# The width-3 convolution of a hybrid decoder trunk, moved from TensorE's diagonal matmuls to ScalarE and VectorE

**Trace summary.** One profiled execution on the slowest core, in us unless ns is written; L12 is line 12 of the kernel. 1 busy time (PEld: TensorE's weight loads), 2 busy tenths in 40 slices (PEclk: granted clock), 3 DMA queues, 4 the chain that ended last, 5 costly groups with the idle time before them and its releaser, 6 DMA issues.

```text
span 2486.0 us, 43358 instructions; the slowest of 8 cores (2475.0 to 2486.0 us)
## 1 busy us (share of the span) xinstructions
PE 2375.2 (96%) x15887; PEld 1414.0 (57%) x15888; DVE 903.2 (36%) x1729; ACT 1042.3 (42%) x1986; POOL 246.8 (10%) x471
## 2 busy tenths in 40 slices
PE   3999999999999899999999999999999999999997
PEld 1555555565767555556565555655555666555564
DVE  1165430326530215451133553031656205365412
ACT  3543541454252454263264344244526316443521
POOL 1111011011111010011010001101000101101000
PEclk9999999999999999999999999999999999999999
DMA  9888576879777995367565466586545745745642
GB/s 172 154 139 133 85 111 90 139 122 161 127 120 114 201 177 89 53 104 117 81 103 97 69 102 100 83 176 149 105 71 85 131 73 98 119 80 90 105 79 75
DMA packets 79755, 278.59 MB, mean 112 GB/s; under 512 B 9600, under 2 KB 11904, under 8 KB 79360
## 3 DMA queue, kind: packets, MB, share of 16 engines
q0 software_dynamic: 67248, 244.38, 61.2%
q1 hardware_dynamic: 12304, 31.43, 4.6%
HBM read 510.42 MB, written 13.65 MB: 211 GB/s over the span
## 4 chain that ended last, share of the span: by engine, by line
PE 83%; DMA 5%; DVE 4%; ACT 3%; issue 3%; SPq 0%; POOL 0%; DVEq 0%; ACTq 0%; POOLq 0%
PE pall L546 83%; DMA wslot<-w_ada 2%; DMA bigB<-xin 1%; DVE bigB L986 1%; DVE bigA L986 1%; DMA wslot<-w_ff 1%; ACT regB L928 1%; DMA xB<-xin 1%; DVE tmp L986 1%; ACT regA L928 0%; DVE xB L986 0%; DVE xA L986 0%; ACT pall L902 0%; DMA xA<-xin 0%; DVE regB L986 0%
## 5 line engine op out<-in xcount | busy, mean ns | idle before, releaser
L546 PE MATMUL pall<-regB,wslot 128*128 128x384 bf16 x3888 | 668.2, 326 | 9.7 <-ACT regB L928 8.5
L546 PE MATMUL pall<-regA,wslot 128*128 128x384 bf16 (+4 forms) x3887 | 642.0, 319 | 6.4 <-ACT regA L928 5.2
L546 PEld LDWEIGHTS pall<-regB,wslot 128*128 128x128 bf16 x3888 | 376.5, 98 | 265.8 <-issue 25.8
L546 PEld LDWEIGHTS pall<-regA,wslot 128*128 128x128 bf16 x3888 | 374.3, 98 | 235.2 <-issue 28.8
L546 PE MATMUL pall<-bigB,wslot 128*128 128x384 bf16 (+1 forms) x2752 | 464.1, 323 | 3.0 <-DVE bigB L986 3.0
L546 PE MATMUL pall<-bigA,wslot 128*128 128x384 bf16 (+1 forms) x2688 | 438.9, 318 | 7.9 <-DMA wslot<-w_ff 4.8
L546 PEld LDWEIGHTS pall<-bigB,wslot 128*128 128x128 bf16 (+1 forms) x2752 | 262.5, 98 | 176.0 <-issue 6.4
L546 PEld LDWEIGHTS pall<-bigA,wslot 128*128 128x128 bf16 x2688 | 262.2, 98 | 162.1 <-issue 15.2
L869 ACT ACTIVATE sqA<-pall 128x384 bf16<-128x384 f32 (+1 forms) x96 | 45.3, 472 | 392.6 <-PE pall L546 392.4
L1285 POOL DMA_DIRECT2D wslot<-w_ff x192 | 101.3, 529 | 898.2 <-PE pall L546 898.2
L856 ACT ACTIVATE bigB<-pall 128x384 bf16<-128x384 f32 x192 | 94.1, 490 | 154.1 <-PE pall L546 154.1
(11 more groups left out here) (119 smaller groups left out, 1744.7 us busy)
## 6 DMA issues: line engine op xcount, KB each, us to landing
wslot<-w_ff POOLq DMA_DIRECT2D x192, 512.0 KB, 7.7
wslot<-w_in POOLq DMA_DIRECT2D x150, 512.0 KB, 10.7
wslot<-w_ada POOLq DMA_DIRECT2D x48, 512.0 KB, 10.0
wslot<-w_brc POOLq DMA_DIRECT2D x24, 512.0 KB, 6.4
wslot<-w_bra POOLq DMA_DIRECT2D x24, 512.0 KB, 6.7
wslot<-w_o POOLq DMA_DIRECT2D x24, 512.0 KB, 7.4
xA<-xin SPq DMA_DIRECT2D x12, 384.0 KB, 12.9
xB<-xin SPq DMA_DIRECT2D x12, 384.0 KB, 15.6
```

The lines of the kernel that those rows point to most:

```text
L546: return e.matmul(out, lhsT=lhsT, rhs=rhs, start=start, stop=stop, **kw)
```

**Old kernel.**

| what | value |
|---|---|
| time, median of 3 runs | 2486.6 us (2485.36 to 2488.3) |
| the profiled execution's own time | 2487.53 us |
| its span on the slowest core | 2486.0 us (cores 2475.0 to 2486.0 us) |
| PE busy | 2375.2 us (96%) |
| DVE busy | 903.2 us (36%) |
| ACT busy | 1042.3 us (42%) |
| POOL busy | 246.8 us (10%) |
| chain that ended last | PE 83%, DMA 5%, DVE 4%, ACT 3%, issue 3% |

**Task.**

```python
def short_conv(u, prefix, conv_w):
    ext = jnp.concatenate([prefix.astype(u.dtype), u], axis=1)
    L = u.shape[1]
    y = conv_w[0] * ext[:, 0:L]
    for j in range(1, CONV_WIDTH):              # CONV_WIDTH = 3
        y = y + conv_w[j] * ext[:, j:j + L]
    return y, ext[:, -(CONV_WIDTH - 1):]

# in trunk_layer, D_MODEL = CONV_DIM = 1024, DEPTH = 2
    h = rms_norm(x, g_pre1) * (1 + sc1) + sh1
    proj = jnp.einsum('bld,de->ble', h, w_in)
    b_g, c_g, xc, q, k, v, gates = jnp.split(proj, SPLITS, axis=-1)
    conv_out, conv_tail = short_conv(c_g * xc, conv_prefix, conv_w)
    y_conv = jnp.einsum('blc,cd->bld', b_g * conv_out, w_br_conv)
    attn_out, k_tail, v_tail = attn_fn(q, k, v, rel_table, sinks)      # window 128
    y_attn = jnp.einsum('bla,ad->bld', attn_out, w_br_attn)
    g_conv, g_attn = jnp.split(jax.nn.sigmoid(gates), N_BRANCH, axis=-1)
    mixed = jnp.einsum('bld,de->ble', g_conv * y_conv + g_attn * y_attn, w_o)
    x = x + ga1 * rms_norm(mixed, g_post1)
    # then a squared-ReLU MLP with the same norms around it
```

**Change tried.** The diagonal matrices, the convolution's matmuls and their PSUM banks are gone. For each channel group ScalarE writes the first tap to a ring of three f32 buffers (`ysum`), and VectorE adds the other two with `scalar_tensor_tensor`, the last one writing bf16 to the place in which ScalarE used to put its copy of b_g. VectorE then multiplies b_g out of its PSUM bank into that place; ScalarE copies it no longer. In the last tile, whose last 128 columns are 16 sequences of 8 tokens, each tap is two instructions. The steps of the convolution move from b_g of B and the branch of A to the three quarters of c_g and x_c behind the first, and b_g of A: one at every second unit.

```diff
--- before.py
+++ after.py
@@ -244,7 +244,7 @@
             seg = kvq(A) + [("restore", g, l)] + gates(A, 0)
             seg = weave(seg, fills_b, spread(len(seg), len(fills_b)))
             S += seg
-            S += weave(kvq(B) + gates(B, 0), [[("diag", g, l, i)] for i in range(4)], [3, 6, 9, 12])
+            S += kvq(B) + gates(B, 0)
             S += [("save", g, l)]
             if (g, l) == (0, 0):
                 S += [("tables",)]
@@ -252,8 +252,10 @@
             S += weave(alternate(gates(A, 1), gates(B, 1), 2), mods[:4], range(3, 4 * len(mods[:4]), 4))
             convA = [[("conv", A, l, m)] for m in range(8)]
             convB = [[("conv", B, l, m)] for m in range(8)]
-            dense = [("uhead", A, l)] + cx(A, 0) + cx(B, 0) + cx(A, 1) + cx(B, 1) + eight("bg", A)
-            dense += weave(eight("bg", B), convA, range(8)) + weave(eight("brc", A), convB, range(8))
+            dense = [("uhead", A, l)] + cx(A, 0)
+            dense += weave(cx(B, 0), convA[:4], range(1, 8, 2)) + weave(cx(A, 1), convB[:4], range(1, 8, 2))
+            dense += weave(cx(B, 1), convA[4:], range(1, 8, 2)) + weave(eight("bg", A), convB[4:], range(1, 8, 2))
+            dense += eight("bg", B) + eight("brc", A)
             blocks = [(A, l, b) for b in Geo(A, l).ablk] + [(B, l, b) for b in Geo(B, l).ablk]
             att = attention_fills(blocks)
             if mods:
@@ -358,7 +360,7 @@
                 p += p % 2
                 self.bank[s] = p % RING
                 p += 2
-            elif (s[0] in DENSE and s[0] != "ff2") or s[0] in ("ada", "conv") or (s[0] == "ff2" and s[4] == 0):
+            elif (s[0] in DENSE and s[0] != "ff2") or s[0] == "ada" or (s[0] == "ff2" and s[4] == 0):
                 self.bank[s] = p % RING
                 p += 1
             if s[0] == "ff2" and s[4]:
...
@@ -470,8 +472,7 @@
     E = sb("E", [128, 2, 16, 64], BF16)
     Esn = sb("Esn", [128, 16, 64], BF16)
     bdm = expS[:, 1, 0:64]
-    diag = sb("diag", [128, 24, 128], BF16)
-    identb = sb("identb", [128, 128], BF16)
+    ysum = sb("ysum", [128, 3, TW], F32)
     ones_m = sb("ones_m", [128, 128], BF16)
     ones64 = sb("ones64", [128, 64], BF16)
     es_t = sb("es_t", [128, 16], F32)
@@ -496,6 +497,7 @@
     ps_full = signal("ps_full")
     a_evac, a_sq, a_rstd, a_hb, a_exp, a_rd, a_set = (signal(n) for n in ("a_evac", "a_sq", "a_rstd", "a_hb", "a_exp", "a_rd", "a_set"))
     v_evac, v_u, v_norm, v_hb, v_prob, v_rd, v_mlp, v_set, v_kv = (signal(n) for n in ("v_evac", "v_u", "v_norm", "v_hb", "v_prob", "v_rd", "v_mlp", "v_set", "v_kv"))
+    a_conv, v_conv = signal("a_conv"), signal("v_conv")
     w_here = [signal("w_here%d" % i, 16) for i in range(NW)]
     x_here = [[signal("x_here%d_%d" % (i, j), 16) for j in range(4)] for i in range(2)]
     x_ahead = [[signal("x_ahead%d_%d" % (i, j), 16) for j in range(4)] for i in range(2)]
@@ -592,7 +594,7 @@
             mt = {"k": 0, "cg": 0, "xc": 1}.get(kind)
             if mt is None:
                 mt = s[3] % 2
-            freed = (v_evac, (s,)) if kind == "xc" else (a_evac, (s,))
+            freed = (v_evac, (s,)) if kind in ("xc", "bg") else (a_evac, (s,))
             dense(s, mt, lo, lambda c: hb[g.S][:, c, g.off + lo:g.W], lambda c: hb_ready(g, "pre1", c), freed)
 
         def values(s):
...
@@ -609,23 +611,6 @@
                     ins = mm(bank(b)[:, (j + 1) * 128:(j + 2) * 128], hb[g.S][:, c, p:p + 128], wv[:, c, 128:256], c == 0, c == NCH - 1)
             ps_full.done(ins, s, *released(s))
             emptied[b] = (a_evac, (s,))
-
-        def conv(s):
-            _, t, l, m = s
-            g = Geo(t, l)
-            b = plan.bank[s]
-            claim(b)
-            pe.wait_ge(v_u, "u", t, l, m)
-            pe.wait_ge(v_set, "diag", g.g, l)
-            if g.S == 0 and g.g > 0:
-                pe.wait_ge(v_u, "head", t, l)
-            for j in range(3):
-                ins = mm(bank(b)[:, g.off + g.lo:g.off + g.P], diag[:, j * 8 + m, :], u_p[g.S][:, m, g.lo + j:g.P + j], j == 0, j == 2)
-            if g.last:
-                for j in range(3):
-                    ins = mm(bank(b)[:, g.P:TW].rearrange("p (s i) -> p s i", i=8), diag[:, j * 8 + m, :], u_s[:, m, :, j:j + 8], j == 0, j == 2)
-            ps_full.done(ins, s)
-            emptied[b] = (v_evac, (s,))
 
         def scores(s):
             _, t, l, b, part = s
...
@@ -850,8 +833,6 @@
                     if t + 1 == NT - 1:
                         act.wait_ge(v_hb, "pre1", t + 1, l, 7)
                 a_evac.done(copy(tmp[:, n % 2, g.off + g.lo_u:g.W], pv[:, g.off + g.lo_u:g.W]), (s,))
-            elif kind == "bg":
-                a_evac.done(copy(big[g.S][:, 16 + s[3], g.lo:TW], mid), (s,))
             elif kind == "ff1":
                 a_evac.done(e.activation(out=big[g.S][:, s[3], g.lo:TW], in_=mid, func=AF.Relu), (s,))
 
@@ -936,6 +917,23 @@
                 act.wait_ge(v_prob, *exps[n - 2])
             a_exp.done(e.activation(out=expS[:, n % 2, :], in_=pair(plan.bank[s]), func=AF.Exp), key)
 
+        def first_tap(s):
+            _, t, l, m = s
+            g = Geo(t, l)
+            n = conv_no[s[1:]]
+            y = ysum[:, n % 3, :]
+            if n >= 3:
+                p = conv_seq[n - 3]
+                act.wait_ge(v_conv, "s" if Geo(*p[:2]).last else "p", 2, *p)
+            act.wait_ge(v_u, "u", t, l, m)
+            if g.S == 0 and g.g > 0:
+                act.wait_ge(v_u, "head", t, l)
+            act.wait_ge(c_here, "all")
+            w = vecsT[:, row(32, l) + m:row(32, l) + m + 1]
+            if g.last:
+                a_conv.done(copy(y[:, g.P:TW].rearrange("p (s i) -> p s i", i=8), u_s[:, m, :, 0:8], scale=w))
+            a_conv.done(copy(y[:, g.lo:g.P], u_p[g.S][:, m, g.lo:g.P], scale=w), s[1:])
+
         def inverse(s):
             _, t, l, b = s
             act.wait_ge(v_rd, "D", t, l, b)
...
@@ -1064,10 +1066,26 @@
         def conv(s):
             _, t, l, m = s
             g = Geo(t, l)
+            y = ysum[:, conv_no[s[1:]] % 3, :]
+            dve.wait_ge(a_conv, *s[1:])
+            for j in (1, 2):
+                o = y if j == 1 else big[g.S][:, 16 + m, :]
+                w = vecsT[:, row(32, l) + 8 * j + m:row(32, l) + 8 * j + m + 1]
+                ins = e.scalar_tensor_tensor(out=o[:, g.lo:g.P], in0=u_p[g.S][:, m, g.lo + j:g.P + j], scalar=w, in1=y[:, g.lo:g.P], op0=ALU.mult, op1=ALU.add)
+                v_conv.done(ins, ("p", j) + s[1:])
+                if g.last:
+                    ins = e.scalar_tensor_tensor(out=wide(o[:, g.P:TW]), in0=u_s[:, m, :, j:j + 8], scalar=w, in1=wide(y[:, g.P:TW]), op0=ALU.mult, op1=ALU.add)
+                    v_conv.done(ins, ("s", j) + s[1:])
+                if j == 1:
+                    dve.wait_ge(v_conv, "s" if g.last else "p", j, *s[1:])
+
+        def gate_conv(s):
+            _, t, l, m = s
+            g = Geo(t, l)
             dve.wait_ge(ps_full, s)
-            dve.wait_ge(a_evac, ("bg", t, l, m))
+            dve.wait_ge(v_conv, "s" if g.last else "p", 2, t, l, m)
             bv = big[g.S][:, 16 + m, g.lo:TW]
-            v_evac.done(tt(bv, bank(plan.bank[s])[:, g.off + g.lo:g.W], bv, ALU.mult), (s,))
+            v_evac.done(tt(bv, bank(plan.bank[s])[:, g.off + g.lo:g.W], bv, ALU.mult), (s,), ("conv", t, l, m))
 
         def prob(s):
             _, t, l, b, part = s
...
@@ -1197,17 +1215,6 @@
             v = big[g.S][:, 2 * i:2 * i + 2, g.lo:TW]
             v_mlp.done(tt(v, v, v, ALU.mult), (t, l, i))
 
-        def diagonals(s):
-            _, gg, l, i = s
-            if i == 0:
-                prev = (gg, 0) if l else ((gg - 1, 1) if gg else None)
-                if prev:
-                    dve.wait_ge(ps_full, ("conv", 2 * prev[0] + 1, prev[1], 7))
-                dve.wait_ge(id_here, "id")
-                dve.wait_ge(c_here, "all")
-            for k in range(6 * i, 6 * i + 6):
-                v_set.done(ts(diag[:, k, :], identb[:], vecsT[:, row(32, l) + k:row(33, l) + k], ALU.mult), *([("diag", gg, l)] if k == 23 else []))
-
         def save(s):
             _, gg, l = s
             if gg == NG - 1:
...
@@ -1247,6 +1254,8 @@
                 uhead(s)
             elif kind == "conv":
                 conv(s)
+            elif kind == "bg":
+                gate_conv(s)
             elif kind == "pr":
                 prob(s)
             elif kind == "dd":
```

More of the change, by code:

```diff
@@ L779, in tensor_program @@
                 values(s)
-            elif kind == "conv":
-                conv(s)
             elif kind == "sc":
@@ L955, in scalar_program @@
                 a_set.done(e.activation(out=E[:].rearrange("p a h i -> p (a h i)"), in_=bstage, func=AF.Exp), ("E",))
-            elif kind in ("k", "v", "q", "gate", "cg", "bg", "ff1"):
+            elif kind in ("k", "v", "q", "gate", "cg", "ff1"):
                 evac(s)
@@ L969, in scalar_program @@
                 inverse(s)
+            elif kind == "conv":
+                first_tap(s)
     tmp_of = {}
@@ L978, in emit @@
```

(5 more changed lines are left out.)

**Predicted.** The prediction took TensorE to bound the kernel where the change acts: 2486.6 us, minus 47 us of diagonal matmuls, plus 7 us of new waits, gave 2447 us, with a range of 2437 to 2468 us.

**Outcome.** Change in run time: -0.72%.

The changed kernel takes 2468.5 us (median of three; 2467.3 to 2470.0 us), against 2486.0 us before: a ratio of 0.9928, with a 95% interval of 0.9909 to 0.9948. The kernel is faster by 17 to 18 us, where 40 us had been forecast, and it lies about 1 us above the range given.

The account below looks back on a forecast made before the run.

Parts of the forecast that it names:

- the range given: Forecast range for the whole kernel's time: 2437 to 2468 us around 2447 us; faster by over 0.2% has chance 0.91.
- the matmuls taken away: Three diagonal matmuls per channel group leave TensorE: 96 groups at 0.49 us make 47 us, all on the path.
- ScalarE does not set the end: ScalarE, beside TensorE, gets 96 first taps of about 0.49 us in place of 96 copies of the same size.
- the term for new waits: New TensorE waits from products queued behind taps and the last pass's smaller pieces: 1 to 1.5 us a pass, 7 in all.
- the room on VectorE behind it: Second quarter of c_g and x_c to tile A's b_g end: VectorE, with 18 us of taps, 56 of 62 us.
- the mechanism that the forecast named: In VectorE's order, products emptying x_c's banks, and the attention's, wait behind taps; part of 7 us of new TensorE waits.
- strongest way to the other side: Taps over 0.56 us or blocking order: VectorE lags, six banks fill, TensorE waits 9+ us a pass; about 2495 us; slower 0.06.

**Why the forecast had the direction right and the size wrong.**

**The main cause of the outcome.** TensorE lost 44 us of matmuls, and 28 us of that came back as waits, because VectorE had at least as much to do in one stretch of each pass as the stretch was long, stayed behind, and emptied the PSUM banks late. With both of VectorE's taps left out, and TensorE's program unchanged, the kernel took 2440.6 to 2441.2 us; with one of the two left out 2443.1 us; with both in place 2468.5 us.

**Right: the matmuls taken away.** The forecast took the convolution's 96 groups of three matmuls at 0.49 us each, by the distance of starts, and had 47 us for them, all on the path. TensorE's busy time fell by 44 us, and the run without VectorE's taps took 46 us less than the kernel before. The part of each pass that lost convolution units and got no taps (tile A's convolution branch and what follows) became shorter by 3.9 to 4.1 us, eight units.

**Right: ScalarE does not set the end.** Its copies of b_g went and its first taps came; a tap took 0.61 us and not the 0.49 us assumed, which did not matter. With one of VectorE's taps left out, ScalarE kept all its first taps and their ring of buffers, and 25 us of the 28 were gone.

**Wrong: the term for new waits, and the room on VectorE behind it.** The forecast set VectorE's work, from the second quarter of c_g and x_c to the end of tile A's b_g, at 56 of 62 us, some 90%, and allowed 1 to 1.5 us of new waits in a pass, 7 us in all, a size that it worked out from no row; there were 28 us. Its room of 6 us was a lack of about 3 us, for three reasons, all to the same side:
- The stretch was taken as roughly 62 us, without its borders having been looked up. By TensorE's timeline a quarter of it is 13.49 us and all four are 54 us. VectorE's old work in it is smaller too, 33.4 us in place of 38 us, so this took 3 us of the room.
- VectorE's products with b_g moved too. Before, the eight of tile A stood in tile B's b_g, behind the stretch; now they stand in tile A's b_g, at 0.47 us from start to start, 8 x 0.47 = 4 us more. The forecast left them out. By this reckoning it is the largest of the three.
- A pair of taps took 1.25 us and not 2 x 0.56: 20 us a pass instead of 18.

With these terms, 33.4 us busy before, 20 us of taps and 4 us of products make an estimated 57 us of work for 54 us: more than fits, and the stretch came out at 56.2 us in pass 3. That sum could be had from the trace of the kernel before, apart from the price of a tap.

Listed busy time does not show this: it gives VectorE 50.7 of the 56.2 us, the very 90% of the forecast. The average hides that the quarters differ (10.43 of 13.49 us in the first, 15.16 of 15.70 us in the fourth) and leaves out the time that an instruction waits for the result just ahead. So 90% on average did not mean room, and the mechanism that the forecast named, products that empty x_c's banks waiting behind taps, was right; its price was a quarter of what came.

The passes were not alike. Beside the run without VectorE's taps, the changed kernel lost 6.0 and 6.4 us in the first two passes, 2.4 and 2.0 us in the two in the middle, and 5.9 and 5.6 us in the last two. In the same four quarters VectorE had been busy before the change for 37.5 and 36.3 us, 33.4 and 33.3 us, and 35.1 and 35.2 us: in the first two passes it also has the adaLN pieces, and in the last two more and smaller pieces, where the forecast named only the last. That these pieces make the difference is likely by these numbers, but no run took them out.

**What shows that it is time on VectorE, and not an order or a bank.** When the third tap of a group was issued behind the next group's second, so that neither waits for the one just ahead, VectorE had 3 us less in each pass, with all the arithmetic kept, and the kernel took 2458.5 us, 10 us less. The order changed too, but the third tap and the buffer that it frees came later by it, not earlier. When ScalarE copied b_g out of its banks again, TensorE waited about as long, at other banks (2472.1 and 2474.1 us).

**The forecast's strongest way to the other side** was that VectorE falls behind and the banks fill, with 9 us of waits or more in each pass. The mechanism came true; its size was 2 to 6 us in a pass, so the time stayed below that of before.

**What stays open.** Moving four of tile B's groups into tile B's b_g, to where VectorE has room, made 2479.2 us. The stretch up to tile B's b_g got shorter, by 9 us over the six passes, but the first tap then came late from ScalarE, behind the attention's reciprocal, TensorE waited for what hung on it (2.20 us in pass 3), and tile B's b_g got longer by 18 us. Whether the stretch could be relieved with ScalarE's taps left in their early place was not tried.

**What to carry to other kernels.**

When work moves from the bounding engine to another, add up the other engine's work for the very stretch in which it lands: look up the stretch's borders in the timeline, count also what the reordering brings into it, and take prices from start to start. Look at parts of the stretch, and do not take an average below 100% for room. Here, in the middle passes, 80% (43.4 of 54 us) cost next to nothing, and with about 57 us of work for 54 us, 3 us taken off the engine in each pass gave back 1.3 to 2.3 us of time. The waits show at whichever bank the late engine empties next; the label of such a wait names that bank and not the cause. Before moving a step closer to its use, check what stands ahead of its first half on the other engine.

**What the runs showed of the hardware.**

- Two VectorE instructions of which the second waits for the first's result start 0.72 us apart (128x384, `scalar_tensor_tensor`), and 0.53 us apart when the second does not need it; listed durations, 0.61 us, overlap in the second case. The Trainium skill, VectorE: DVE Perf Modes, section The DRAIN you can't avoid, has it from eight `tensor_copy` in a row that a semaphore after each costs nothing extra beside one after the last. For an instruction that needs the result just ahead of it the measurement here differs: setting the pairs apart saved 0.19 us for each pair and 10 us for the kernel.
- A `scalar_tensor_tensor` of 384 columns is listed at 613 to 618 ns, a `tensor_tensor` of 384 columns at 555 ns. ScalarE's copy with a scale vector, bf16 from SBUF to f32 in SBUF, is listed at 605 to 609 ns, beside 489 ns for the plain copy out of PSUM to bf16 in the kernel before.
- A wait of TensorE can cost more than its length. In the run with four groups moved, behind a wait of 2.20 us, the granted clock was 0.64 in a window of 3 us and 0.50 in the first 2 us of it, the lower of the two levels, 1.2 GHz, and 24 matmuls took 5.47 us instead of 4.07: 1.4 us on top. In passes 1, 4, 5 and 6 of that run windows of 6 us at the same place show 0.72 to 0.74. It does not follow every such wait: in pass 2 both this run and the changed kernel have a wait of 2.40 us; behind it the clock fell to 0.50 in the first and stayed at 1.00 in the second, as it did behind the waits of 0.5 to 0.7 us in pass 3; why, no run here shows. The Trainium skill, TensorE: Matmul & The Clock Gate, Part 1, has the same two levels, 1.2 GHz after idleness and 2.4 GHz after activity; the trace agrees, with 0.64 behind the wait of 2.20 us and 1.00 ahead of it.
